# Constants in the main block, token pieces by ScalarE's queue, a held weight tile, and an earlier mean in the norm

### Which function is being tuned?

```python
def layer_norm(x, g, b):
    xf = x.astype(jnp.float32)
    mu = xf.mean(-1, keepdims=True)
    var = jnp.square(xf - mu).mean(-1, keepdims=True)
    return ((xf - mu) * lax.rsqrt(var + LN_EPS) * g.astype(jnp.float32) + b.astype(jnp.float32)).astype(x.dtype)
...
def peer(x, w_query, sub_keys, u_emb, v_emb):
...
        u = u_emb[eidx]
        hval = jax.nn.gelu(jnp.einsum('thkd,td->thk', u, xb, preferred_element_type=jnp.float32), approximate=False)
        w = (g * hval).astype(xb.dtype)
        return jnp.einsum('thk,thkd->td', w, v_emb[eidx])
...
    for i in range(DEPTH):
...
            mix = diff_attention(x, da_w_qkv[j], da_lambda[j], da_subln_g[j], da_w_o[j], lambda_init, cos, sin)
...
            mix = swa_attention(x, sw_w_qkv[j], sw_b_qkv[j], sw_sinks[j], sw_w_o[j], sw_b_o[j], cos, sin)
        x = layer_norm(DN_ALPHA * x + mix, ln1_g[i], ln1_b[i])
        x = layer_norm(DN_ALPHA * x + peer(x, pk_w_query[i], pk_sub_keys[i], pk_u[i], pk_v[i]), ln2_g[i], ln2_b[i])
```

### What does the change do?

The identity, the rank numbers and the selection matrix are made inside the main block and no longer in a block of their own, with waits in front of their first users. The four loads of token pieces are issued by ScalarE's queue and no longer by SyncE's. SyncE issues the second weight tile once the second token piece has landed. In the norm VectorE subtracts the mean (and multiplies by the gain) before it waits for the root, and the reciprocal stands behind that wait.

```diff
--- before.py
+++ after.py
@@ -203,37 +203,6 @@
         self.wait(self.mark(ins))
 
 
-def constants(nc, ctx):
-
-    def sb(name, shape):
-        return ctx.enter_context(nc.sbuf_tensor(name, shape, F32))
-
-    ident, iota_rank, sel = sb("ident", [P, P]), sb("iota_rank", [P, K]), sb("sel", [P, TB])
-    with ExitStack() as inner:
-        cleared = inner.enter_context(nc.semaphore("cleared"))
-        ident_ready = inner.enter_context(nc.semaphore("ident_ready"))
-        block = inner.enter_context(nc.Block())
-
-        @block.gpsimd
-        def _(pool):
-            pool.memset(ident[:], 0.0).then_inc(cleared, 1)
-            pool.iota(iota_rank[:], pattern=[[1, K]], base=0, channel_multiplier=0,
-                      allow_small_or_imprecise_dtypes=True).then_inc(cleared, 1)
-            pool.wait_ge(cleared, 2)
-            pool.affine_select(out=ident[:], in_=ident[:], compare_op=ALU.not_equal, fill=1.0, base=0,
-                               pattern=[[-1, P]], channel_multiplier=1).then_inc(ident_ready, 1)
-            pool.wait_ge(ident_ready, 1)
-
-        @block.vector
-        def _(dve):
-            dve.wait_ge(ident_ready, 1)
-            dve.tensor_reduce(sel[:], ident[:].rearrange("p (q t) -> p t q", t=TB), AX.X, ALU.add
-                              ).then_inc(ident_ready, 1)
-            dve.wait_ge(ident_ready, 2)
-    return ident, iota_rank, sel
-
-
-
 def sin_products(dve, x, sin, crossed):
 
     for q in range(4):
@@ -261,14 +230,13 @@
     CHUNKS = 10
     GROUPS = 4
     with ExitStack() as ctx:
-        ident, iota_rank, sel = constants(nc, ctx)
-
         def sb(name, shape, dt=F32):
             return ctx.enter_context(nc.sbuf_tensor("ew_" + name, shape, dt))
 
         def sem(name):
             return ctx.enter_context(nc.semaphore("ew_" + name))
 
+        ident, iota_rank, sel = sb("ident", [P, P]), sb("iota_rank", [P, K]), sb("sel", [P, TB])
         x = sb("x", [P, BLOCKS, W])
         offsets, first_core, others = sb("offsets", [P, BLOCKS]), sb("first_core", [P, 1]), sb("others", [P, 1])
         first_q, window_q, route_q, offered_x = (sb(n, [P, W]) for n in ("first_q", "window_q", "route_q", "offered_x"))
@@ -365,6 +333,7 @@
         QCOLS = [slice(q * (W), (q + 1) * (W)) for q in range(QUARTERS)]
 
 
+        cleared, ident_ready, sel_ready = sem("cleared"), sem("ident_ready"), sem("sel_ready")
         got = [sem(f"got{n}") for n in range(RING)]
         xrep_ready = sem("xrep_ready")
         dot_done, gelu_done, diag_ready, pv_done, joined = (sem(n) for n in (
@@ -472,10 +441,8 @@
                 sp.dma_start(w[:, g % W_RING], a["da_w"][g]).then_inc(w_loaded[g % W_RING], 16)
 
             load(0)
-            for n in range(4):
-                sp.dma_start(x_stage[:, 2 * n:2 * n + 2], a["x_t"][:, 2 * n:2 * n + 2]).then_inc(xt_loaded[n], 16)
-                if n == 1:
-                    load(1)
+            sp.wait_ge(xt_loaded[1], 16)
+            load(1)
             load(2)
             sp.dma_start(cos0[:], a["cos_t"]).then_inc(consts_loaded, 16)
             sp.dma_start(sin0[:], a["sin_t"]).then_inc(consts_loaded, 16)
@@ -558,6 +525,12 @@
 
         @block.gpsimd
         def _(pool):
+            pool.memset(ident[:], 0.0).then_inc(cleared, 1)
+            pool.iota(iota_rank[:], pattern=[[1, K]], base=0, channel_multiplier=0,
+                      allow_small_or_imprecise_dtypes=True).then_inc(cleared, 1)
+            pool.wait_ge(cleared, 2)
+            pool.affine_select(out=ident[:], in_=ident[:], compare_op=ALU.not_equal, fill=1.0, base=0,
+                               pattern=[[-1, P]], channel_multiplier=1).then_inc(ident_ready, 1)
             for m in range(BLOCKS):
                 for k in range(STEPS):
                     if m == 0 and k == 0:
@@ -1013,6 +986,7 @@
                   "turn_queries": turn_queries, "window_scores": window_scores, "turn_exps": turn_exps,
                   "window_values": window_values, "turn_output": turn_output, "output": output,
                   "route_queries": route_queries, "turn_route_queries": turn_route_queries}
+            pe.wait_ge(ident_ready, 1)
             for n in range(WARM):
                 pe.matmul(cb[:, n % 2, 0:P], ident[:], ident[:], start=True, stop=True)
             for g in range(V0):
@@ -1238,6 +1212,8 @@
 
                 s = m * STEPS + k
                 at = slice(k, k + 1)
+                if s == 0:
+                    act.wait_ge(sel_ready, 1)
                 act.wait_ge(dot_done, s + 1)
                 if s >= 4:
                     act.wait_ge(pv_done, sums_done(s - 3))
@@ -1325,6 +1301,8 @@
                   "root": root, "copy_turned": copy_turned, "keys_twice": keys_twice, "keys_raw": keys_raw,
                   "copy_queries": copy_queries, "window": window, "copy_exps": copy_exps, "copy_output": copy_output,
                   "copy_route_queries": copy_route_queries, "route_queries": route_queries}
+            for n in range(4):
+                act.dma_start(x_stage[:, 2 * n:2 * n + 2], a["x_t"][:, 2 * n:2 * n + 2]).then_inc(xt_loaded[n], 16)
             split(0)
             for c in range(C):
                 act.wait_ge(xt_loaded[c // 2], 16)
@@ -1642,14 +1620,14 @@
                 add_up(b, cb[:, 3, 2 * P:] if b else cb[:, 2, 0:W], op0_out, b + 1)
                 moments_of((b,), var0_ready)
 
-            def normed(slots, kind):
+            def normed(slots, kind, rooted):
 
                 first, end = slots[0], slots[-1] + 1
-                own.mark(dve.reciprocal(rstd[:, first:end], std[:, first:end]))
                 for slot in slots:
-                    last = own.mark(dve.scalar_tensor_tensor(out=x[:, slot], in0=x[:, slot], scalar=mean[:, slot:slot + 1],
-                                                             in1=ln[:, kind, 0], op0=ALU.subtract, op1=ALU.mult))
-                own.wait(last)
+                    own.mark(dve.scalar_tensor_tensor(out=x[:, slot], in0=x[:, slot], scalar=mean[:, slot:slot + 1],
+                                                      in1=ln[:, kind, 0], op0=ALU.subtract, op1=ALU.mult))
+                dve.wait_ge(*rooted)
+                own.link(dve.reciprocal(rstd[:, first:end], std[:, first:end]))
                 for slot in slots:
                     last = dve.scalar_tensor_tensor(out=x[:, slot], in0=x[:, slot], scalar=rstd[:, slot:slot + 1],
                                                     in1=ln[:, kind, 1], op0=ALU.mult, op1=ALU.add)
@@ -1657,9 +1635,8 @@
 
             def norm_first(b):
 
-                dve.wait_ge(std0_ready, b + 1)
                 dve.wait_ge(ln0_loaded, 16)
-                normed((b,), 0).then_inc(x0_ready, 1)
+                normed((b,), 0, (std0_ready, b + 1)).then_inc(x0_ready, 1)
 
             def add_sums(m):
                 dve.wait_ge(pv_done, sums_done(last_gather(m)))
@@ -1687,10 +1664,10 @@
 
             def norm(n):
                 kind, j = NORMS[n]
-                dve.wait_ge(std_ready, n + 1)
                 last = kind == "out" and j > 5
                 dve.wait_ge(*((ln1_loaded, 16) if last else (ln_mid_loaded, 16)))
-                normed(norm_slots(kind, j), 0 if last else ("ln1_0", "halo", "mixed", "out").index(kind)).then_inc(x_ready, 1)
+                normed(norm_slots(kind, j), 0 if last else ("ln1_0", "halo", "mixed", "out").index(kind),
+                       (std_ready, n + 1)).then_inc(x_ready, 1)
                 if kind != "halo":
                     dve.wait_ge(x_ready, n + 1)
 
@@ -1749,6 +1726,9 @@
                   "route": route, "add_sums": add_sums, "add_window": add_window, "choose": choose,
                   "moments": moments, "norm": norm, "keys_values": keys_values, "queries": queries,
                   "window": window, "window_values": window_values}
+            dve.wait_ge(cleared, 2)
+            dve.wait_ge(ident_ready, 1)
+            dve.tensor_reduce(sel[:], ident[:].rearrange("p (q t) -> p t q", t=TB), AX.X, ALU.add).then_inc(sel_ready, 1)
             split_low(0)
             for c in range(C):
                 dve.wait_ge(xh_ready, c + 1)
```

### Where does the old version spend its time?

The page is one execution under the profiler, slowest core; times in us unless marked ns, Lnnn a source line. Parts: engine busy times, 40 slices in busy tenths (PEclk is TensorE's granted clock), DMA queues, the critical chain, the costliest instruction groups (busy, mean ns, idle before and its releaser), DMA issues.

```text
span 991.5 us, 15393 instructions; the slowest of 8 cores (975.4 to 991.5 us)
## 1 busy us (share of the span) xinstructions
PE 567.5 (57%) x5546; PEld 281.3 (28%) x5546; DVE 638.4 (64%) x1742; ACT 448.9 (45%) x1121; POOL 297.7 (30%) x263
## 2 busy tenths in 40 slices
PE   8899984565464466442655544653566367533332
PEld 7788751221221122111422202310232023200000
DVE  3666227857875877545755678477675886696344
ACT  3775335745663654633333533462345345452222
POOL 0000002433343433322133443333433344334330
PEclk9899996775786576657756755685758565755555
DMA  8556537999999999999999899999999989789995
GB/s 221 185 192 198 184 120 245 307 339 344 331 332 340 339 338 320 323 317 340 330 332 322 268 323 340 339 330 339 331 334 333 342 284 317 248 281 334 339 344 188
DMA packets 49772, 295.30 MB, mean 298 GB/s; under 512 B 8216, under 2 KB 9760, under 8 KB 18720
## 3 DMA queue, kind: packets, MB, share of 16 engines
q0 software_dynamic: 36864, 251.68, 75.7%
q1 hardware_dynamic: 12832, 42.63, 13.6%
HBM read 310.54 MB, written 0.52 MB: 314 GB/s over the span
## 4 chain that ended last, share of the span: by engine, by line
DMA 34%; PE 23%; DVE 20%; ACT 12%; issue 8%; another core or an unknown queue 1%; POOL 1%; SPq 0%; POOLq 0%; DVEq 0%; ACTq 0%
DMA ring<-in_pk_uv,ew_eidx 32%; PE accA L837 6%; DVE ring L1540 5%; DVE accB L1540 2%; DMA da_w<-in_da_w 2%; ACT ew_gelu L1244 2%; ACT L1244 2%; PE cb L980 2%; PE cb L716 2%; ACT ew_diag L1248 1%; ACT ew_xrep L1234 1%; PE accA L613 1%; PE cb L676 1%; PE cb L995 1%
## 5 line engine op out<-in xcount | busy, mean ns | idle before, releaser
L575 POOL DMA_INDIRECT ring<-in_pk_uv,ew_eidx x256 | 296.9, 1160 | 669.6 <-PE accA L837 458.3
L837 PE MATMUL accA<-ring,ew_diag 128*32 128x256 f32 x2048 | 237.2, 553 | 347.1 <-ACT ew_diag L1248 339.0
L1540 DVE SCALAR_TENSOR_TENSOR ring<-ring,ew_xrep 128x1024 f32<-128x1024 f32 x192 | 232.5, 1223 | 150.6 <-DMA ring<-in_pk_uv,ew_eidx 149.3
L1244 ACT ACTIVATE ew_gelu<-sel,ew_h 128x32 f32<-128x32 f32 x256 | 81.8, 319 | 335.0 <-DVE ring L1540 243.5
L837 PEld LDWEIGHTS accA<-ring,ew_diag 128*32 128x32 f32 x2048 | 54.1, 131 | 500.1 <-ACT ew_diag L1248 443.0
L1540 DVE SCALAR_TENSOR_TENSOR accB<-ring,ew_xrep 128x1024 f32<-128x1024 f32 x64 | 78.8, 1232 | 45.5 <-DMA ring<-in_pk_uv,ew_eidx 43.7
L1248 ACT ACTIVATE ew_diag<-ew_gelu,ew_gates 128x32 f32<-128x32 f32 x256 | 82.3, 321 | 9.2
L1234 ACT ACTIVATE ew_xrep<-ew_x 32x256 f32<-32x256 f32 x128 | 52.8, 413 | 3.5 <-issue 1.8
L1548 DVE TENSOR_TENSOR da_whl<-da_w,da_whl 128x1024 fp32r<-128x1024 f32 x24 | 29.3, 1220 | 23.3 <-ACT da_whl L1072 23.3
L1244 ACT ACT_TABLE_LOAD x32 | 41.1, 1283 | 0.6
L1072 ACT ACTIVATE da_whl<-da_w 128x1024 fp32r<-128x1024 f32 x24 | 25.5, 1061 | 21.3 <-DMA da_w<-in_da_w 21.0
(11 more groups left out here) (267 smaller groups left out, 1024.6 us busy)
## 6 DMA issues: line engine op xcount, KB each, us to landing
da_w<-in_da_w SPq DMA_DIRECT2D x24, 512.0 KB, 4.6
ew_sw_w<-in_sw_w SPq DMA_DIRECT2D x8, 640.0 KB
da_wo<-in_da_w_o SPq DMA_DIRECT2D x8, 512.0 KB, 5.6
ring<-in_pk_uv,ew_eidx POOLq DMA_INDIRECT x256
ew_wo<-in_sw_w_o SPq DMA_DIRECT2D x8, 512.0 KB
ew_wq<-in_pk_wq SPq DMA_DIRECT2D x8, 512.0 KB
ew_wq<-in_pk_wq SPq DMA_DIRECT2D x1, 3072.0 KB, 10.6
da_x_stage<-in_x_t SPq DMA_DIRECT2D x4, 512.0 KB, 9.7
```

Of the source, the lines that this page charges most:

```text
L575: pool.indirect_dma_start(out=ring[s % RING], out_offset=None, in_=a["pk_uv"], in_offset=bass.IndirectOffsetOnAxis(ap=eidx[:, m % 2, k:k + ...
L837: pe.matmul(accA[quad, m % 2, 0:W], diag[:, s % 4], ring[s % RING][:, D:][:, cols], start=(k == 0), stop=(k == STEPS - 1)).then_inc(pv_don ...
L1244: act.activation(spread[:, s % 4], sel[:], ACT.Gelu, scale=h[:, m % 2, at]).then_inc(gelu_done, 1)
L1540: dve.scalar_tensor_tensor(out=u_times_x, in0=u, scalar=1.0, in1=xrep[:, b], op0=ALU.mult, op1=ALU.mult, accum_out=h[:, b, k:k + 1]).then_ ...
```

### What were the times without the change?

| | |
|---|---|
| median of 3 runs | 994.74 us |
| lowest and highest | 989.75 and 995.18 us |
| the profiled execution's own time | 993.27 us |
| its span on the slowest core (core 5) | 991.5 us |
| spans of the eight cores | 975.4 to 991.5 us |
| TensorE busy | 567.5 us (57%) |
| VectorE busy | 638.4 us (64%) |
| ScalarE busy | 448.9 us (45%) |
| GpSimd busy | 297.7 us (30%) |
| share of the chain of waits: gathers into the ring | 32% |

### What was predicted before the run?

The prediction took loading to pace the start and transfers shared by eight cores the later stages. It summed 1.5 us at the start, 0.5 for first and last norm and 0.3 between to about 2.3 of 994.7: 992.4 us, range 988 to 996.5.

### What happened to the run time?

New time over old: 0.997, so close to no change.

The changed kernel takes 989.31 us (median of 22 runs, 987.42 to 998.33), the kernel before 993.46 us (22 runs, 987.92 to 1004.07). The ratio is 0.997, with a 95% interval of 0.9956 to 0.9984: 3.0 us less, between 1.6 and 4.4. The ratio compares undisturbed runs alone and is not taken from the two medians, which differ by 4.15 us.

The account below looks back on a forecast made before the run.

Parts of the forecast that it names:

- the head start: Start of the kernel: first weight transfer goes out at about 0.8 us, not 2.5; the 1.7 us pass through nearly whole.
- its term: Start of the kernel: 1.5 us gained in all, from the earlier loads with the hold working against them.
- the term for the middle norms: Norms between first and last, in the long stage ending in gathers: VectorE idle time given back, 0.3 us.
- The second weight tile is held: Start: its load begins after the second pair of token pieces and should land at 12 to 14 us, before at 14.1.
- the forecast's landing near 9 us: Start: estimated landing of the second pair of token pieces, after which the second weight tile's transfer starts.
- the forecast's own count: Start: the second tile's split stands ahead of the last four token pieces; its low part releases the fourth tile at 16.5 us.
- The forecast's sum: Whole kernel: 1.5 us at the start, 0.5 at first and last norm, 0.3 between; about 2.3 us of 994.7.
- The norm: 0.25 us each for the first and the last: First and last norm: subtraction done during the root's wait starts final scaling some 0.25 us earlier, 0.5 us together.
- The way to the other side: Start: held tile lands at 16 us, delays fourth tile and rotary chain 2 us or more; 997 us; slower by over 0.5%: 0.06.

### Why was the prediction right, and where it missed?

The measured cause, first. The kernel gains 3.0 us (ratio 0.997), and the traces show 3.1 us of gain at the first gather. The larger part is the head start: with the block of constants gone, the loads go out at 0.75 and no longer at 2.49 us. Taken alone it moved the sixth weight tile from 42.98 to 41.36 us; put back alone, it moved it from 40.09 to 42.56. That is 1.6 to 2.5 us of the 2.9 us gained by that tile, read from one trace of each kernel, whose means are good to about half a microsecond. The whole times are too coarse to show it: with the constants alone the kernel took 0.9993 of the time before (0.9973 to 1.0013). The rest is TensorE's clock, which the change restores by moving a pause. In the changed kernel the fifth tile takes 5.68 us and not 7.66, because it comes at full clock and not at half. The hold (the second weight tile waits for the second token piece) makes TensorE pause in its first tile and not ahead of the fifth. It also delays the loads; what the new queue and the hold bring together by the sixth tile is 0.4 to 1.3 us. It is the less certain part: in a second trace of the same start, that of the kernel with the old norm, three of eight cores still had the half clock and the fifth tile took 6.30 us in the mean.

*The predicted 992.4 us, 2.3 us less, within 0.5%.* Right: 3.0 us less, and 989.31 us lies in the range of 988 to 996.5. The range was wide enough to hold no change at all (994.7), and that the total came so near is in part luck: the start gave about twice its term, for a reason that was not in the sum, and the term for the middle norms can't be found in the traces.

*The head start of 1.7 us passes nearly whole, as loading sets the pace.* Right. Taken alone it gave 1.6 us.

*The second weight tile is held until the second token piece has landed, lands at 12 to 14 us, and 1.5 us are gained at the start.* This step failed in its landing time and in its mechanism. The split of the tile began at 15.45 us in the mean of the cores, later than the 13.57 before, because its transfer began only when the second token piece had landed (at 10.09 us on core 5) and then took 6.77 us, where the forecast's landing near 9 us and then at 12 to 14 leaves it 3 to 5. TensorE paused 2.8 to 5.4 us in the middle of its first tile. By the forecast's own count that should have eaten the gain of the start: the last two token pieces (the forecast writes four; they are four chunks) are copied behind that split, and TensorE began its second tile 2.9 us later than before. It did not, and the traces show two reasons. TensorE's lateness went into the pause of 3.07 us that it had ahead of the fifth tile, of which 0.43 us were left. And the fourth weight tile, whose split the fifth tile's start hangs on, came 1.3 us earlier (25.23 against 26.50 us): its load was issued 1.9 us later (17.82 against 15.92), but took 7.4 us from issue to split and no longer 10.6. The forecast's sum had no term for that. From issue to split it was 10.3 to 11.0 us in four traced kernels with all loads on one queue, and 7.1 to 7.6 us in four with the token pieces on ScalarE's. The start gave 2.9 us by the sixth tile and not 1.5.

*What the forecast did not see: the clock.* It counted waits and no speeds. Before, TensorE paused 2.1 to 3.5 us ahead of the fifth tile and then ran at a granted clock of 0.50 to 0.77 between 35 and 40 us. After, it was at 1.00 on seven cores and 0.91 on the eighth, whose fifth tile still took 6.87 us. That this is a cause and no companion was shown by filling the pause of the kernel before with 24 small multiplications that compute nothing: the fifth tile fell from 7.66 to 5.56 us, the sixth came 1.8 us earlier, and the kernel took 991.45 us against 994.42 us (0.9967, 95% interval 0.9942 to 0.9992). The delay that the hold makes and the pause that it removes nearly cancel. Without the hold the fifth tile started 1.0 us earlier and took 1.7 us longer; the 0.7 us between them are no more than two traces of the same start differed by (40.09 and 40.85 us at the sixth tile). Whether the hold is worth anything in the whole time stays open: 0.9985 (0.9957 to 1.0013) without it, 0.997 with it.

*The norm: 0.25 us each for the first and the last, and 0.3 us between.* The mechanism was right, the size a little off: mean to final scaling fell from 0.94 to 0.62 us, 0.32 us at the last norm. At the first norm it fell by as much (from 0.95 us, 141.37 to 142.32, to 0.63, 139.06 to 139.69, on core 5), of which about 0.2 us reached the first gather: 3.1 us gained there against 2.9 by the sixth tile. Between them the means show nothing coming back, 828.6 us before and 828.7 after from the first gather to the last norm, but a single core's time for this stretch differed by up to 13.9 us between the two traces, so the term of 0.3 is neither shown nor refuted. With the norm as it was, the kernel took 991.11 us against 994.42 us (0.9965, 0.9943 to 0.9987), which is the full gain within this interval.

*The way to the other side: the held tile lands at 16 us, delays the fourth tile by 2 us, and the kernel takes 997 us.* Half of it happened. The tile landed at about 15.4 us in the mean and 16.9 us on core 5, but the fourth tile was not late. With the block put back, and so without the head start, it was: its split began at 27.22 us against 26.50 before, and even so the kernel was not slower (0.9982, 0.9964 to 0.9999).

*The sum.* 2.9 us by the sixth tile, some 0.2 more by the first gather and 0.3 at the last norm are 3.4 us if nothing comes between, inside the measured 1.6 to 4.4.

### What carries over to other kernels?

A wait on TensorE can have two prices: its length, and the work behind it at half clock (2.1 us in one tile here). Where a stage waits for loads in any case, ask where the engine will pause, not only how long, and look at the granted clock just behind each pause. A few multiplications that compute nothing, put into the pause (0.12 us each here, 24 of them), bought 1.8 us by the sixth tile, where the rearranged loads bought 0.4 to 1.3. And a transfer's time belongs to what is under way beside it: reread it before it is put into a sum for another order of loads. Before one core's timeline is compared in two traces, average the milestone over all cores: one core said that the head start was lost, eight said that it passed.

### What did the runs show of the hardware?

The length of a pause alone did not say whether the low clock came behind it. On core 2 of the kernel before, TensorE paused 2.14 us ahead of the fifth tile, with these windows:

```profile
30.00:35.00 5.00, 2.86 (x26) 2.72 (x25) 3.35 (x6) 4.87 (x9) 0.00 (x0) 1.00 0.67 210
35.00:40.00 5.00, 5.00 (x15) 3.95 (x16) 4.59 (x11) 4.00 (x8) 0.00 (x0) 0.66 0.53 120
```

With the norm put back in the changed kernel, a pause of 1.63 us ahead of the fifth tile on core 3 was followed by the low clock, and one of 3.47 us in the first tile on core 7 was not (each the first multiplication after the pause, then the window behind it):

```profile
34.72 0.47 PE L586 MATMUL accA<-da_xh,da_whl 128*128 128x512 f32 x1 [1.63 <-DVE da_whl L1526]
35.00:40.00 5.00, 5.00 (x16) 3.93 (x15) 4.26 (x10) 3.59 (x6) 0.00 (x0) 0.66 0.71 219
```

```profile
18.55 0.50 PE L586 MATMUL accA<-da_xh,da_whl 128*128 128x512 f32 x1 [3.47 <-DVE da_xl L1736]
20.00:25.00 5.00, 5.00 (x36) 4.57 (x35) 1.43 (x2) 0.19 (x1) 0.00 (x0) 1.00 0.96 289
```

The token pieces on a queue of their own did not land as if alone. In the changed kernel the four were issued together with the first weight tile by 3.3 us, and the first tile's split then began at 7.90 us in the mean (6.79 before, with issues 1.7 us later), at 5.06 us with the constants alone and one queue. The Trainium skill says in "DMA: Bandwidth & Descriptors" (Issuing engines are not separate DMA queues) that transfers started by several engines run on the same 16 DMA engines and interleave. These runs agree: the weight tile came 2.8 us later with the pieces beside it (7.90) than with the pieces behind it (5.06), and as much with the block in place (9.62 against 6.79).

One chip granted some cores less than the full clock in the middle of dense work on TensorE. Core 7 with the constants alone, where the same stretch is at 1.00 on core 0:

```profile
100.00:110.00 10.00, 10.00 (x52) 7.43 (x51) 5.42 (x11) 4.19 (x7) 0.00 (x0) 0.81 0.57 194
```

It had no part in the change: each of the four kernels that ran there had 0.81 to 0.88 in this stretch on cores 4 to 7 and 1.00 on cores 0 to 3. With the constants alone core 7 took 103.8 us from the sixth tile to the first norm, where core 0 took 98.9. It was not this chip alone: with the constants and the filled pause, on another chip, cores 6 and 7 had 0.81 in this stretch.
